# Strided rows for the third value group, fewer value moves, and attention outputs placed earlier in a two-layer decoder trunk

## What was changed

The weight load of the third value group's projections reads every fourth position (`slice(s, S, RES)`), so a staged tile `s` holds one residue, and four DMAs (one for each class) of 32 rows move it instead of sixteen of 8 rows. The staging buffers of that group, and the waits that guard them, change accordingly. `attend` of the first three heads of a quad runs after half 10 of the next head instead of after half 12, where it followed the residue logits; `at_output`, `y_low` and `y_high` move with it from the gate tile to the last key tile. In the hgrn2 layer `kT_copy` of a quad's last head, `y_low`, and one `add_out` of the last quad change places on ScalarE and VectorE.

```diff
--- before.py
+++ after.py
@@ -122,7 +122,6 @@
 CLASSES = 4
 MEM = P // CLASSES
 PAIR = P + MEM
-STEPS = P // (CLASSES * RES)
 TILES = [(0, 0)] + [(b, c) for b in range(1, ST) for c in (b - 1, b)] + [(r, g) for g in (1, 2) for r in range(RES)]
 NATURAL = 2 * ST - 1
 TURNED = NATURAL + RES
@@ -198,8 +197,8 @@
         def staged(q, group, s):
 
             if q is None:
-                return rows[:, 4 + s if group == 1 else 4 + s if s < 2 else 6 + s, :]
-            return rows[:, 8 + s % 2, :] if group == 1 else qk[:, s, :]
+                return rows[:, 4 + s if group == 1 else 8 + s if s < 2 else 2 + s, :]
+            return rows[:, 8 + s % 2, :]
         staged_hg = qk[:, 4:6, :]
         stat = sb("stat", [P, 2, 2, ST])
         stat_o = sb("stat_o", [P, 2, 2, ST])
@@ -478,10 +477,8 @@
                     _, bank, filled = AT.event(q, 2 * ST + s + (0 if q is None else AT.heads))
                     wait_turn(pool, pool_met, bank_free[bank], filled + 1)
                     for c in range(CLASSES):
-                        for r in range(RES):
-                            own = c * MEM + s * STEPS
-                            pool.dma_start(v_sb[2][own:own + STEPS, r, :],
-                                           staged(q, 2, s)[c * RES + r::CLASSES * RES, :]).then_inc(v_moved[s], 16)
+                        pool.dma_start(v_sb[2][c * MEM:(c + 1) * MEM, s, :], staged(q, 2, s)[c::CLASSES, :])\
+                            .then_inc(v_moved[s], 16)
 
             def move_residues(q):
 
@@ -556,7 +553,7 @@
                     for k in (2 * i, 2 * i + 1):
                         if q is None and s == 0:
                             pe.wait_ge(u_ready, KT + k + 1)
-                        cols = slice(s * P, (s + 1) * P)
+                        cols = slice(s, S, RES) if group == 2 else slice(s * P, (s + 1) * P)
                         ins = split_matmuls(psum, lambda a: u[a][:, k, cols],
                                             lambda b: w[b][:, slot, (k % 2) * S:(k % 2 + 1) * S], k == 0, k == KT - 1)
                     if i == 3:
@@ -859,10 +856,8 @@
                     return pT_far[:, :, first:first + n, :].rearrange("p i t n -> p t i n")
 
                 if h == 0:
-                    for moved in r_moved:
-                        pe.wait_ge(moved, (g // HQ + 1) * 16 * RES)
-                    for moved in v_moved:
-                        pe.wait_ge(moved, (g // HQ + 1) * 16 * CLASSES * RES)
+                    for moved in r_moved + v_moved:
+                        pe.wait_ge(moved, (g // HQ + 1) * 16 * CLASSES)
                 by_class = p_O[:, :].rearrange("p (m c r) -> p r c m", c=CLASSES, r=RES)
                 for c in range(ST):
 
@@ -880,9 +875,7 @@
 
                 if h == HQ - 1 and half == 3:
                     transposes(g, q, (0, 1, 2))
-                elif half == (5 if h == HQ - 1 else 2 * GA - 1):
-                    if h < HQ - 1:
-                        residue_logits(g + 1, q, h + 1)
+                elif half == (5 if h == HQ - 1 else 9):
                     attend(g, q, h)
 
             def at_body(q, last):
@@ -893,7 +886,7 @@
                             attention(head(q, h - 1), q, h - 1, half - 1)
                         if half == 2 * K1:
                             natural_logits(q, h)
-                        elif half == 2 * GA and h == 0:
+                        elif half == 2 * GA:
                             residue_logits(head(q, h), q, h)
                 for half in range(KT if last else 2 * AT.pro):
                     if last:
@@ -943,14 +936,18 @@
 
             def move_values(q, group, e, s, bank):
 
-                moves = 16 * RES
+                moves = 16 * CLASSES
                 turn = 0 if q is None else q + 1
-                if q is None and group == 2 and s < 2:
-                    act.wait_ge(r_moved[s], moves)
+                if q is None and group == 2 and s >= 2:
+                    act.wait_ge(r_moved[s - 2], moves)
                 elif q is not None and group == 1 and s < 2:
-                    act.wait_ge(r_moved[s + 2], turn * moves)
+                    act.wait_ge(v_moved[s + 2], turn * moves)
                 elif q is not None and group == 1:
                     act.wait_ge(r_moved[s - 2], (turn + 1) * moves)
+                elif q is not None and s < 2:
+                    act.wait_ge(r_moved[s + 2], (turn + 1) * moves)
+                elif q is not None:
+                    act.wait_ge(v_moved[s - 2], (turn + 1) * moves)
                 raw_u = q is None and group == 1
                 nc.scalar.activation(staged(q, group, s), value_bank(AT, q, e)[:, :], ACT.Copy,
                                      scale=cols[:, 8 + s:9 + s] if raw_u else 1.0).then_inc(bank_free[bank], 1)
@@ -1137,10 +1134,9 @@
                     act.wait_ge(proj_done, number + 1)
                     nc.scalar.activation(eg[:, :], proj[bank][:, :], ACT.Exp, scale=-1.0).then_inc(sigma_step, 1)
                     split_hi(HG, q, 3 * h + G_, last)
-                    if h == HQ - 1:
-                        kT_copy(g)
                     sigmoid(g)
                 g = head(q, HQ - 1)
+                kT_copy(g)
                 square(g)
                 if not last:
                     copy_values(HG, q, 0, HG.heads)
@@ -1221,13 +1217,13 @@
                         number, bank, _ = AT.event(q, 7 * h + i)
                         if i == K0 and h:
                             merge_exps(before)
+                        if i == K2 and h:
+                            y_high(before + H, h - 1)
                         if i == K1:
                             exps(g, 0, nat_logits, nat_probs)
                         if i == GA:
                             load_natural(g)
                             exps(g, ST, res_logits, res_probs)
-                            if h:
-                                y_high(before + H, h - 1)
                             if not (last and h == HQ - 1):
                                 split_hi(AT, q, 7 * h + i, last)
                                 store_residue(g)
@@ -1242,8 +1238,6 @@
                                 split_hi(AT, q, 7 * h + i, last)
                         else:
 
-                            if h == 0 and i < ST:
-                                act.wait_ge(v_moved[i], (q + 1) * 16 * CLASSES * RES)
                             o, src = qk[:, i, :], proj[bank][:, :]
                             if i == K1:
                                 o = qk[:, i, :].rearrange("p (r i) -> p r i", r=RES)
@@ -1606,20 +1600,19 @@
                     early = last and h == HQ - 1
                     decays(link, q, h, g, early)
                     split_lo(HG, q, 3 * h + Q_, last)
-                    if h and h < HQ - 1:
+                    if h and not early:
                         y_low(before, h - 1)
                     bound_gate(g)
                     split_lo(HG, q, 3 * h + G_, last)
-                    if h == HQ - 1 and not early:
-                        y_low(before, h - 1)
                 g = head(q, HQ - 1)
                 gate(HG, q, HQ - 1, g, 3 * (HQ - 1) + G_)
                 if last:
                     add_out(HG, q, HG.heads, 0)
                 mask_scores(g)
+                if last:
+                    add_out(HG, q, HG.heads + 1, 1)
                 states(link, g)
                 if last:
-                    add_out(HG, q, HG.heads + 1, 1)
                     add_out(HG, q, HG.heads + 2, 2)
                 osq_low(g)
                 if last:
@@ -1739,18 +1732,16 @@
                 for h in range(HQ):
                     g, before = head(q, h), head(q, h - 1) if h else None
                     for i in range(7):
+                        if i == K2 and h:
+                            at_output(before)
+                            y_low(before + H, h - 1)
                         if i == K1 and h == 0:
-                            for moved in r_moved:
-                                dve.wait_ge(moved, (q + 1) * 16 * RES)
-                            for moved in v_moved[0:2]:
-                                dve.wait_ge(moved, (q + 1) * 16 * CLASSES * RES)
+                            for moved in r_moved + v_moved:
+                                dve.wait_ge(moved, (q + 1) * 16 * CLASSES)
                         if i == K1:
                             biases(g, 0, bias_n[:, :], nat_done, bias_loaded[0], p_S, nat_logits, link)
                         if i == GA:
                             biases(g, ST, bias_r[:, :], res_done, bias_loaded[1], p_S, res_logits, link)
-                        if i == GA and h:
-                            at_output(before)
-                            y_low(before + H, h - 1)
                         if i == K0 and h:
                             merge_and_scale(link, before)
                             turn_blocks(before)
```

## The computation

```python
HG_CHUNK = 32
DILATED_GROUPS = ((128, 1), (512, 4), (2048, 16))   # (window, dilation)

def dilated_attention_mixer(u, w_in, rel_bias, w_out):
    B, S, _ = u.shape
    W = D_INNER
    outs, lses = [], []
    for g, (window, dilation) in enumerate(DILATED_GROUPS):
        base = 3 * g * W
        q = proj_cols(u, w_in, base, W).reshape(B, S, ATT_HEADS, ATT_HEAD_DIM)
        k = proj_cols(u, w_in, base + W, W).reshape(B, S, ATT_HEADS, ATT_HEAD_DIM)
        v = proj_cols(u, w_in, base + 2 * W, W).reshape(B, S, ATT_HEADS, ATT_HEAD_DIM)
        table = rel_bias[:, g * ATT_HEADS:(g + 1) * ATT_HEADS]
        o, lse = dilated_group(q, k, v, table, window, dilation)
        outs.append(o)
        lses.append(lse)
    wts = jax.nn.softmax(jnp.stack(lses, axis=0), axis=0)
    o = jnp.einsum('gbsh,gbshe->bshe', wts, jnp.stack(outs, axis=0)).reshape(B, S, W)
    gate = proj_cols(u, w_in, 3 * N_GROUPS * W, W)
    y = o * jax.nn.silu(gate.astype(jnp.float32))
    return y.astype(u.dtype) @ w_out
```

## The kernel as it stood

| | |
|---|---|
| median of three runs | 1599.31 us (1599.24 to 1599.36) |
| the profiled execution's own time | 1599.36 us |
| its span | 1597.4 us |
| PE matmul busy | 1584.9 us (99%) |
| PE weight load busy | 1310.0 us (82%) |
| DVE, ACT, POOL busy | 811.4, 638.0, 344.0 us |
| granted TensorE clock, mean | 0.998 |

### Profiler output for the unedited kernel

One profiled execution on the slowest core, in us unless ns is written; L12 is line 12 of the kernel. 1 busy time (PEld: TensorE's weight loads), 2 busy tenths in 40 slices (PEclk: granted clock), 3 DMA queues, 4 the chain that ended last, 5 costly groups with the idle time before them and its releaser, 6 DMA issues.

```text
span 1597.4 us, 23936 instructions
## 1 busy us (share of the span) xinstructions
PE 1584.9 (99%) x8764; PEld 1310.0 (82%) x8764; DVE 811.4 (51%) x1413; ACT 638.0 (40%) x1084; POOL 344.0 (22%) x646
## 2 busy tenths in 40 slices
PE   9999999999999999999999999999999999999997
PEld 7888888888887888888888888888888888888886
DVE  6874675575577734444333454433344432444446
ACT  7553453454354533333232333332333422343332
POOL 5700000000000091222072221128022204502210
PEclk9999999999999999999999999999999999999999
DMA  6634223223321454444254444436343434544421
GB/s 186 187 93 118 79 79 105 81 77 97 100 79 43 126 145 104 104 104 117 73 136 110 117 101 93 99 99 152 90 110 91 113 72 126 138 99 103 104 71 66
DMA packets 266627, 167.05 MB, mean 105 GB/s; under 512 B 59264, under 2 KB 240080, under 8 KB 266544
## 3 DMA queue, kind: packets, MB, share of 16 engines
q1 hardware_dynamic: 204592, 139.01, 32.3%
q0 software_dynamic: 19952, 26.07, 5.8%
q10 hardware_dynamic: 42000, 0.79, 1.4%
HBM read 144.37 MB, written 5.71 MB: 94 GB/s over the span
## 4 chain that ended last, share of the span: by engine, by line
PE 97%; DVE 1%; ACT 1%; DMA 1%; SPq 0%; issue 0%; DVEq 0%
PE proj L526 84%; PE inner L526 3%; PE inner L875 2%; PE inner L870 2%; PE inner L828 1%; PE inner L809 1%; PE inner L743 1%; PE inner L746 1%; PE inner L714 1%; PE inner L732 1%; DMA raw<-hg_w_in 1%; PE inner L824 0%; PE inner L722 0%; PE inner L843 0%; DVE v L1803 0%; PE inner L753 0%
## 5 line engine op out<-in xcount | busy, mean ns | idle before, releaser
L1308 DVE TENSOR_TENSOR w_lo<-raw,w_hi 128x1024 fp32r<-128x1024 f32 x252 | 307.4, 1221 | 465.1 <-ACT w_hi L924 462.3
L526 PE MATMUL proj<-u_hi,w_hi 128*128 128x512 f32 x1280 | 505.5, 395 | 0.0
L526 PE MATMUL proj<-u_hi,w_lo 128*128 128x512 f32 x1280 | 499.3, 390 | 0.0
L526 PE MATMUL proj<-u_lo,w_hi 128*128 128x512 f32 x1280 | 498.6, 390 | 0.0
L924 ACT ACTIVATE w_hi<-raw 128x1024 fp32r<-128x1024 f32 x252 | 265.3, 1053 | 144.5 <-PE proj L526 131.2
L526 PEld LDWEIGHTS proj<-u_hi,w_hi 128*128 128x128 f32 x1280 | 240.4, 188 | 52.4 <-issue 4.0
L526 PEld LDWEIGHTS proj<-u_hi,w_lo 128*128 128x128 f32 x1280 | 240.3, 188 | 51.3
L526 PEld LDWEIGHTS proj<-u_lo,w_hi 128*128 128x128 f32 x1280 | 240.6, 188 | 48.3
L526 PE MATMUL proj<-w_hi,u_hi 128*128 128x512 f32 x440 | 174.3, 396 | 0.6 <-DVE u_lo L1372 0.4
L526 PE MATMUL proj<-w_hi,u_lo 128*128 128x512 f32 x440 | 171.5, 390 | 0.0
L526 PE MATMUL proj<-w_lo,u_hi 128*128 128x512 f32 x440 | 171.4, 390 | 0.0
(11 more groups left out here) (203 smaller groups left out, 1646.3 us busy)
## 6 DMA issues: line engine op xcount, KB each, us to landing
raw<-at_w_in SPq DMA_DIRECT2D x160, 512.0 KB, 4.7
raw<-hg_w_in SPq DMA_DIRECT2D x63, 512.0 KB, 4.2
rows<-qx POOLq DMA_DIRECT2D x192, 44.0 KB, 3.0
raw<-hg_w_out SPq DMA_DIRECT2D x16, 512.0 KB, 3.5
raw<-at_w_out SPq DMA_DIRECT2D x16, 512.0 KB, 5.1
v<-rows POOLq DMA_DIRECT2D x64, 64.0 KB, 2.1
v<-qk POOLq DMA_DIRECT2D x192, 16.0 KB, 2.8
v<-x SPq DMA_DIRECT2D x4, 512.0 KB, 6.0
```

The source lines that it names most:

```text
L526: ins = nc.tensor.matmul(bank[:, :], stationary(a), moving(b), start=(first and n == 0), stop=(last and n == 2))
L1308: nc.vector.tensor_tensor(w["lo"][:, slot, :], raw[:, slot, :], w["hi"][:, slot, :].bitcast(F32), ALU.subtract).then_inc(w_ready, 1)
```

## Measured

The kernel now needs 0.68% more time.

The kernel became slower: 1611.14 us in the median (1606.84 to 1611.74), beside 1599.28 us before. The ratio is 1.0068, with a 95% interval of 1.0050 to 1.0086. Two things stand out: the span of the profiled execution, which itself took 1612.31 us, has grown by 13.2 us (1610.6 against 1597.4 us), and the times now lie 5 us apart where they lay within 0.2 us.

The account below looks back on a forecast made before the run. TensorE was taken to bound the kernel. 1599.3 us plus 1.2 us for attend returns gave 1600.5 us, less a few tenths for hgrn2 waits: 1600.4 us predicted, range 1598.0 to 1607.0 us.

Parts of the forecast that it names:

- TensorE sets the time, and relief of the other engines is off the path: Whole kernel: TensorE busy 1584.9 of 1597.4 us, so work taken from GpSimd, ScalarE, VectorE and DMA queues gains nothing.
- The early attend groups have 4 us of slack, so no wait appears: Inner heads' attend: would begin near 658 us, slowest block move lands near 654 us, so some 4 us remain.
- Each return to the projections costs 0.1 us more, twelve of them 1.2 us: Early attend groups, no longer directly after residue logits: twelve more returns to the projections, about +1.2 us.
- The strided loads are hidden, 0 us: Third value group's 384 weight loads: 128 columns doubled to 210 ns still fit the 0.23 us between matmuls; counted 0.
- the pessimistic case: Strongest way to slower: strided load's whole record grows 188 to 293 ns, 63 ns paid 384 times, +24 us, about 1624 us.
- The reordered hgrn2 steps can only give back, 1.3 us at most: hgrn2 layer: the new order can return at most PE's 1.3 us of waits for VectorE; a few tenths counted.

## Afterwards

### Why the prediction was wrong

**The main cause.** The attention output matmuls (attend) of the first three heads of each quad, the inner heads, were moved 5.5 us earlier, and there TensorE sometimes has to wait for the last probability block moved by DMA. In the profiled execution it did so twice, for 5.2 us in all, and with the lower clock that followed the first wait these two places cost 7.2 us. Put back in their old places, with all else changed, the kernel took 1604.5 us instead of 1611.1. What makes the block late is a small store on another DMA queue. ScalarE stores 1024 softmax statistics as 4 B pieces at about the time of the last moves, and a move whose packets overlap them may land late: in the traces of this study 6 to 13 us after the last issue, instead of 2 to 5. The longest landing of a block move is 8.6 to 13.1 us in each of the six traces with the 4 B store, and 4.9 and 5.0 us in the two with larger pieces. With the store in 32 B pieces and everything else as changed, the longest landings fell from 10.0 and 9.6 us to 3.7 and 3.9 us, the waits were gone and the kernel took 1605.4 us. In the kernel before with only the early attend, the same change of the store took the time from 1602.4 us (up to 1608.5) to 1600.2 us (up to 1600.8).

The data were not late, only the signal. In the changed kernel's trace no packet of the GpSimd queue (q0) moves between 922.5 and 931 us, while the landing of the last block is at 930.3 us. The DMA view of that stretch (queue, packets, MB, share) lists only these queues:

```profile
q1 hardware_dynamic: 329, 0.17, 21.8%
q10 hardware_dynamic: 33, 0.00, 0.2%
```

The 33 packets of q10 are the last of the 4 B store, and they end by 922.7 us; q1 carries weights. The Trainium skill, "DMA: Bandwidth & Descriptors", Queues, rings and completion order, says that the semaphore increment of a DMA is a strongly ordered write, which lands only after every earlier write from that DMA engine, across its queues. The traces agree: the packets of the moves have ended by 922.5 us, and the increment comes 7.8 us later. The store is late in the same way: it was issued at 920.9 us, and its own 16 completion signals come 9.6 to 11.1 us after that, from 930.5 us on. With 32 B pieces all signals of the store at that head are there 2.4 us after its issue. The same page of the Trainium skill (Specifications) says that transfers below 512 B are done by read-modify-write; 32 B pieces lie below that too and did no harm here, so that rule alone does not tell the two stores apart. That 4 B writes in DRAM are what the signal of the moves waits for is inferred from the effect of the store's shape and from the store's own late completion; no run shows the writes themselves. The larger pieces are also fewer, 128 instead of 1024, and no run tells number from size.

**Step by step.**

- *TensorE sets the time, and relief of the other engines is off the path.* Right in that nothing was gained: GpSimd's busy time fell from 344.0 to 240.5 us without effect. But off the path did not mean without harm, since GpSimd also issues the block moves that attend waits for (next step).
- *The early attend groups have 4 us of slack, so no wait appears.* This is the step that failed. It took the slowest landing of one head, 5.3 us, as a bound, where the trace of the kernel before already had a landing of 9.0 us at another head, which leaves about half a microsecond of the 9.5 us between the last issue and attend's new place. In the changed kernel the landings reached 10.0 us and TensorE waited 3.1 and 2.1 us. The step also took the issue times as fixed. With fewer and larger value moves GpSimd stands idle for 1.7 to 2.1 us in the middle of the block moves of the first inner head in the second, third and fourth quad, and in the second and third this pushes the last moves into the statistics store. In the fourth, the moves ended before the store in every trace. Why GpSimd pauses was not found. In all five traces with the new value moves it pauses after the same block move of the same head, though their times there lie up to 17 us apart, so the pause goes with the order of the issues and not with the time. The new order in the hgrn2 layer was in all five too, and no run separates the two.
- *Each return to the projections costs 0.1 us more, twelve of them 1.2 us.* Too large. Without a wait an early group cost 0.03 us, 0.3 to 0.4 us for twelve; the residue logits and the attend group part at almost no price. The kernel before with only the early attend and the larger pieces of the store stayed within 0.4 us of its old time.
- *The strided loads are hidden, 0 us.* Wrong in size. The load grew from 188 to 310 ns, a little more than the 293 ns of the pessimistic case. But that case charged the whole excess to the 0.23 us slot, 63 ns per load, and the trace charges 8.5 ns: 384 loads cost 3.25 us. With the attend late in both, contiguous loads gave back 2.65 us. The Trainium skill, "SBUF — State Buffer", Door 1: The DMA port swizzle, says that SBUF has 16-byte lines, that at least two accesses should fall in each for full bandwidth, and that each access in a new line pays. A step of four float32 is 16 bytes, so every element is in a line of its own, and the trace's 310 ns agree. The same passage of the Trainium skill says that one can stride for free up to four float32; here a load with just that step took 122 ns more, and the measurement decides.
- *The reordered hgrn2 steps can only give back, 1.3 us at most.* Wrong in sign. The 1.3 us were also read too low, as they are the waits for VectorE of the projection matmuls alone; with the 0.5 us of another line TensorE's waits for VectorE were 1.8 us in the trace before. In the last head of a quad `y_low` now stands ahead of the split of a weight tile on VectorE, and TensorE waits for that tile; with `kT_copy` behind the sigmoid, it waits 0.6 us for kT in the last quad. By the starts of the same matmuls this is 2.0 us; with attend in its old place and contiguous loads the kernel was still 2.1 us above the one before. That `y_low` and `kT_copy` are the steps at fault is read from the traces; no run put them back.

VectorE at the end of the first quad of hgrn2, before (L1308 is the split, L1528 `y_low`) and after (L1302 and L1522); start us, us:

```profile
118.25 0.42 DVE L1445 TENSOR_SCALAR eg<-eg 128x512 f32<-128x512 f32 x1
118.58 1.22 DVE L1308 TENSOR_TENSOR w_lo<-raw,w_hi 128x1024 fp32r<-128x1024 f32 x1
119.72 0.68 DVE L1528 TENSOR_TENSOR y_lo<-y_f,y_hi 128x512 fp32r<-128x512 f32 x1
```

```profile
118.28 0.68 DVE L1522 TENSOR_TENSOR y_lo<-y_f,y_hi 128x512 fp32r<-128x512 f32 x1
118.88 0.42 DVE L1439 TENSOR_SCALAR eg<-eg 128x512 f32<-128x512 f32 x1
119.21 1.22 DVE L1302 TENSOR_TENSOR w_lo<-raw,w_hi 128x1024 fp32r<-128x1024 f32 x1
```

The split starts 0.63 us later, and TensorE falls 0.46 us behind there, once in each of the first three quads.

In sum, the changed kernel stood 11.9 us over the kernel before. With the attend groups put back 4.7 us of these were left, with the larger pieces of the store 5.6 us, each beside the kernel before measured with it. So some 6 to 7 us are the late landings at the early attend groups, 2.7 to 3.3 us the strided loads and about 2 us the hgrn2 order. The 32-row value moves cost nothing that was seen directly; the pause may be their doing.

### What to carry to other kernels

When TensorE is busy 99% of the time, moving the consumer of a DMA earlier among its matmuls gains nothing in itself, and it spends slack that hid rare late landings. Take the slack from the maximum over all occurrences in the trace, not from a typical one, and leave room beyond it: the longest landing in the trace before was 9.0 us, and later traces had 10.0, 11.4 and 13.1 us. Look at which scattered small stores on other queues overlap the transfer that is waited for. A change of access pattern that "fits" in the shadow of a matmul is not free for that: here it was 8.5 ns each, 384 times.

### What the runs showed of the hardware that was not expected

- A DMA's completion came 7.8 us after the queue's last packet when it overlapped a store of 1024 pieces of 4 B from another queue, and about 1 us after it when the store was made in 128 pieces of 32 B. The store's own completion took 8.3 to 11.8 us in the first shape and 1.4 to 2.4 us in the second.
- At the end of a wait of TensorE of 3.1 us the granted clock fell to the lower level for 3.4 us, and eight matmuls took 3.16 us instead of 1.75: this place cost 4.8 us, half as much again as the wait. The wait of 2.1 us that ended at 1201.9 us was followed by none of it.
- A load of 128 float32 columns with a step of four took 310 ns, 122 ns more than a contiguous one, and delayed the matmul stream by only 8.5 ns.
